# One packed key tile and a twelfth row buffer in a hybrid attention and expert block

### Which function is being tuned?

```python
qg = qb.reshape(b_, Q_BLOCK, ATTN_KV_HEADS, grp, HEAD_DIM)        # 2 key groups of 4 heads
s = jnp.einsum('bqhgd,bqkhd->bqhgk', qg, k_sel) * (HEAD_DIM ** -0.5)
...
q = (xb @ w_q).reshape(PEER_TOKEN_BLOCK, PEER_HEADS, 2, PEER_HALF)
s = jnp.einsum('thid,hikd->thik', q, sub_keys)
sv, si = lax.top_k(s, PEER_TOPK)
...                                                               # 8 heads x 16 experts a token
u_sel = jnp.take(u, eidx, axis=0)
act = jax.nn.gelu(jnp.einsum('thkd,td->thk', u_sel, xb), approximate=False) * g
v_sel = jnp.take(v, eidx, axis=0)
return jnp.einsum('thk,thkd->td', act, v_sel)
```

### What does the change do?

The keys of group 0 and group 1 used to lie in two tiles, each with its 64 features twice, once per half of the partitions; now they lie in one tile, group 0 in the lower and group 1 in the upper half. So that a query head meets its group in its own half, ScalarE copies the queries in another order (head h beside head h+4). The projection's rotary step has 2 heads fewer (20 of 22, or 12 of 14 in the first two blocks), one 128x128 transpose and some copies per block are gone. The freed 4 KB per partition are a twelfth row buffer. The first 48 u rows use buffers 6 to 11 instead of 7 to 10. Some tiles of block 0's mixer that lay in the fourth part of `KV` lie in the new buffer.

```diff
@@ -43,7 +43,7 @@
 TAKEN = -3e38
 LOW = -2e38
 
-RING = 11
+RING = 12
 GR = 8
 PAIRS = SLOTS // 2
 SHORT = TOPK // P
@@ -54,7 +54,7 @@
 FOLD_GAP = 6
 LEAD = 1.14
 EARLY = 48
-FIRST_ROW, FEW_ROWS = 7, 4
+FIRST_ROW, FEW_ROWS = 6, 6
 
 
 
@@ -284,9 +284,9 @@
         A2 = sb("A2", D)
         B2 = sb("B2", D)
         P2 = sb("P2", D)
-        KV = sb("KV", 4 * SEQ)
-        k0T, k1T, kiT = (KV[:, i * SEQ:(i + 1) * SEQ] for i in range(3))
-        vv = grid(KV[:, 3 * SEQ:4 * SEQ], NB)
+        KV = sb("KV", 3 * SEQ)
+        kT, kiT = KV[:, 0:SEQ], KV[:, SEQ:2 * SEQ]
+        vv = grid(KV[:, 2 * SEQ:3 * SEQ], NB)
         keysT = grid(sb("keysT", HEADS * P), HEADS)
         W = sb("W", 16384 + 7168)
         w_in_sb = grid(W[:, 0:KC * D_IN], KC)
@@ -335,27 +335,28 @@
         b_row = KV[0:1, 0:2 * D]
         late_buf = [ring[:, 6400 + i * D:6400 + (i + 1) * D] for i in range(2)]
         late_acc = [B2, h2c, B2, h2c]
-        keys_raw = grid(KV[:, 3072:4096], HEADS)
+        keys_raw = grid(KV[:, 2048:3072], HEADS)
         cosT, sinT = diags[:, 0:256], diags[:, 256:512]
         ang, ang2 = ring[:, 10240:10496], ring[:, 10496:10752]
         modrow = ring[:, 8448:9472]
 
         hT = grid(ring[:, 0:D], KC)
         stag = ring[:, D:D + 2560]
-        raw = ring[:, 3584:4992]
-        rot = ring[:, 4992:6400]
+        raw = ring[:, 3584:4864]
+        rot = ring[:, 4864:6144]
         rtmp = mix[:, 0:704]
 
-        kv4 = grid(KV, 4)
-        eqT = grid(kv4[:, 0, 512:1024], 4)
-        ezs, eat, essd = (kv4[:, i, 512:1024] for i in (1, 2, 3))
+        kv3 = grid(KV, 3)
+        eqT = grid(kv3[:, 0, 512:1024], 4)
+        ezs = kv3[:, 1, 512:1024]
+        eat, essd = ring[:, 11264:11776], ring[:, 11776:12288]
         eSC, exdt, exw = P2, P2[:, 0:512], P2[:, 512:1024]
         ePT = eL = x1c
         ecv = grid(ring[:, 8448:9472], CT)
         ebtok, ecbm, eyy = ring[:, 8448:8704], grid(ring[:, 8704:8960], 2), ring[:, 8960:9472]
         egh, eyt = grid(ring[:, 9472:10496], HEADS), ring[:, 9472:9984]
         extok, esmall = ring[:, 10496:11008], ring[:, 11008:11056]
-        emixT, eotmp = kv4[:, 0:2, 512:1024], kv4[:, 2:4, 512:1024]
+        emixT, eotmp = kv3[:, 0:2, 512:1024], grid(ring[:, 11264:12288], 2)
         wbuf = [ring[:, 8448 + i * D:8448 + (i + 1) * D] for i in range(2)]
         eh2T = eqpT = grid(ring[:, 6400:7424], KC)
         eqp = ecand = ring[:, 7424:8448]
@@ -908,21 +909,20 @@
                 weave.upto(10 * b)
                 a_rope.wait(act, b, 0)
                 a_proj.wait(act, b, 2)
-                sc.copy(raw[:, 0:512], bank(2))
+                sc.copy(raw[:, 0:512].rearrange("p (i a d) -> p a i d", a=2, d=HD),
+                        bank(2).rearrange("p (a i d) -> p a i d", a=2, d=HD))
                 weave.upto(10 * b + 1)
                 a_proj.wait(act, b, 3)
-                kk = bank(3)[:, 0:128].rearrange("p (g d) -> p g d", g=2)
-                for twice in range(2):
-                    sc.copy(raw[:, 512:768].rearrange("p (g t d) -> p g t d", g=2, t=2)[:, :, twice, :], kk)
+                sc.copy(raw[:, 512:640], bank(3)[:, 0:128])
                 if not few_keys(b):
-                    sc.copy(raw[:, 896:1152], bank(3)[:, 256:512])
+                    sc.copy(raw[:, 768:1024], bank(3)[:, 256:512])
                 sc.copy(vv[:, b, :], bank(3)[:, 128:256])
                 weave.upto(10 * b + 2)
                 a_proj.wait(act, b, 4)
                 if not few_keys(b):
-                    sc.copy(raw[:, 1152:1408], bank(4)[:, 0:256])
+                    sc.copy(raw[:, 1024:1280], bank(4)[:, 0:256])
                 for twice in range(2):
-                    sc.copy(raw[:, 768 + 64 * twice:832 + 64 * twice], bank(4)[:, 256:320])
+                    sc.copy(raw[:, 640 + 64 * twice:704 + 64 * twice], bank(4)[:, 256:320])
                 sc.copy(grid(dtwi, NB)[:, b, :], bank(4)[:, 320:336]).then_inc(a_raw.sem, 1)
                 weave.upto(10 * b + 3)
                 if b == 0:
@@ -937,8 +937,8 @@
                 sc.copy(stag[:, 0:512] if b else eqT.rearrange("p a n -> p (a n)"), bank(2))
                 if not few_keys(b):
                     sc.copy(stag[:, 512:1024], bank(3))
-                for i, kT in enumerate((k0T, k1T, kiT)):
-                    last = sc.copy(grid(kT, NB)[:, b, :], bank(4)[:, i * P:(i + 1) * P])
+                for i, keys in enumerate((kT, kiT)):
+                    last = sc.copy(grid(keys, NB)[:, b, :], bank(4)[:, i * P:(i + 1) * P])
                 last.then_inc(a_rot.sem, 1)
 
             act.wait_ge(s_mod, 1)
@@ -1123,9 +1123,8 @@
                 a_rot.wait(pe, 1, 0)
                 pe.wait_ge(s_mod, 2)
                 for h in range(HEADS):
-                    half = slice(h % 2 * HD, h % 2 * HD + HD)
-                    at = h % 2 * 4 + h // 2
-                    last = te.matmul(pair[:, at * P:(at + 1) * P], eqT[half, h // 2, :], (k0T, k1T)[h // 4][half, 0:P],
+                    half = slice(h // 4 * HD, h // 4 * HD + HD)
+                    last = te.matmul(pair[:, h * P:(h + 1) * P], eqT[half, h % 4, :], kT[half, 0:P],
                                      start=True, stop=True)
                 last.then_inc(e_scores, 1)
                 yield 12
@@ -1152,8 +1151,7 @@
                 pe.wait_ge(e_tok, 1)
                 yield 20
                 for h in range(HEADS):
-                    at = h % 2 * 4 + h // 2
-                    last = te.matmul(pair[:, at * HD:(at + 1) * HD], grid(ePT, HEADS)[:, at, :],
+                    last = te.matmul(pair[:, h * HD:(h + 1) * HD], grid(ePT, HEADS)[:, h, :],
                                      vv[:, 0, h // 4 * HD:(h // 4 + 1) * HD], start=True, stop=True)
                 last.then_inc(e_av, 1)
                 yield 21
@@ -1260,8 +1258,8 @@
                     pe.wait_ge(s_mod, 2 * b + 1)
                 turn(bank(2), rot, 4)
                 if not few_keys(b):
-                    turn(bank(3), rot[:, 896:1408], 4)
-                turn(bank(4), rot[:, 512:896], 3).then_inc(a_rps.sem, 1)
+                    turn(bank(3), rot[:, 768:1280], 4)
+                turn(bank(4), rot[:, 512:768], 2).then_inc(a_rps.sem, 1)
 
             pe.wait_ge(s_mod, 1)
             pe.wait_ge(s_keysT, 1)
@@ -1335,10 +1333,9 @@
                         sread.wait(pe, b, h)
                     elif nb > SHORT:
                         relu.wait(pe, b, HEADS)
-                    half = slice(h % 2 * HD, h % 2 * HD + HD)
-                    kT = (k0T, k1T)[h // 4]
+                    half = slice(h // 4 * HD, h // 4 * HD + HD)
                     for part in wide_steps:
-                        last = te.matmul(SB[:, part], qT[half, h // 2, :], kT[half, part], start=True, stop=True)
+                        last = te.matmul(SB[:, part], qT[half, h % 4, :], kT[half, part], start=True, stop=True)
                     last.then_inc(sps.sem, 1)
 
                 cuts = turns(nb)
@@ -1624,7 +1621,7 @@
                     weave.upto(10 * b + i)
                 a_raw.wait(vec, b, 1)
                 a_rps.wait(vec, b, 0)
-                heads = 14 if few_keys(b) else 22
+                heads = 12 if few_keys(b) else 20
                 r3, o3 = (grid(tile[:, 0:heads * HD], heads) for tile in (raw, rot))
                 t3 = grid(rtmp[:, 0:heads * HALF], heads)
                 cos = over_first(grid(cosT, NB)[:, b, :], heads)
@@ -1737,11 +1734,8 @@
                 add_late(2, 1, 2)
                 yield 20
                 vec.wait_ge(e_av, 1)
-                even_odd = eat.rearrange("p (i s d) -> p s i d", s=2, d=HD)
-                for i in range(2):
-                    last = ve.tensor_tensor(even_odd[:, i], grid(pair[:, i * 256:(i + 1) * 256], 4),
-                                            over_last(rsums[:, i * 4:(i + 1) * 4], HD), ALU.mult)
-                last.then_inc(e_attn, 1)
+                ve.tensor_tensor(grid(eat, HEADS), grid(pair[:, 0:512], HEADS), over_last(rsums, HD), ALU.mult)\
+                    .then_inc(e_attn, 1)
                 add_late(2, 3, 4)
                 yield 21
                 for g in range(2):
```

### What does the profiler show before the change?

How to read it: one execution, slowest core, us unless ns; L and a number is a source line. 1 busy time by engine, 2 the same in 40 slices (tenths; PEclk the granted TensorE clock), 3 DMA queues, 4 the chain that set the end, 5 groups by cost and what they waited for, 6 DMA issues and landing times.

```text
span 3718.4 us, 39825 instructions
## 1 busy us (share of the span) xinstructions
PE 2457.8 (66%) x13292; PEld 1108.8 (30%) x13292; DVE 2451.0 (66%) x5312; ACT 758.0 (20%) x1911; POOL 2365.5 (64%) x2146
## 2 busy tenths in 40 slices
PE   7889926755685657655765667665865667655556
PEld 4665622312241213321331224221431224311111
DVE  2632656577757795788667876789677886744441
ACT  1211102112221222121311222121311222111111
POOL 1000146677757776777677776777577776777775
PEclk9999967877687777777687767787678877767788
DMA  7432289899979998999889997999789997899998
GB/s 267 156 128 74 84 321 341 281 350 336 349 266 375 353 379 279 348 366 358 323 299 364 343 345 264 355 357 350 275 303 360 336 348 257 329 351 407 397 407 339
DMA packets 328279, 1163.60 MB, mean 313 GB/s; under 512 B 38021, under 2 KB 46213, under 8 KB 326153
## 3 DMA queue, kind: packets, MB, share of 16 engines
q0 software_dynamic: 299008, 1088.06, 79.7%
q1 hardware_dynamic: 29066, 72.98, 5.5%
HBM read 1147.54 MB, written 13.37 MB: 312 GB/s over the span
## 4 chain that ended last, share of the span: by engine, by line
PE 32%; DMA 18%; issue 17%; DVE 14%; POOL 14%; ACT 4%; POOLq 0%; ACTq 0%; DVEq 0%
POOL ring L777 14%; DMA ring<-in_peer_v,idxv 10%; PE ps L1419 10%; DMA ring<-in_peer_u,idxu 6%; DVE ring L1686 5%; PE ps L1240 4%; PE ps L1393 3%; PE ps L1381 3%; PE ps L1341 2%; PE ps L1079 2%; PE ps L1355 2%; PE ps L1249 1%; PE ps L1330 1%; PE ps L1099 1%; PE ps L1400 1%
## 5 line engine op out<-in xcount | busy, mean ns | idle before, releaser
L1419 PE MATMUL ps<-ring,diags 64*64 64x512 f32 x8192 | 1387.0, 809 | 1000.4 <-DMA ring<-in_peer_v,idxv 814.0
L1686 DVE CUSTOM_DVE_ANT_0 ring<-ring,HX 128x1024 f32<-128x1024 f32 x1024 | 1237.6, 1222 | 549.4 <-DMA ring<-in_peer_u,idxu 542.7
L777 POOL DMA_INDIRECT ring<-in_peer_u,idxu x1024 | 1148.5, 1122 | 501.3 <-issue 280.1
L777 POOL DMA_INDIRECT ring<-in_peer_v,idxv x1024 | 1175.9, 1148 | 393.6 <-issue 292.5
L1419 PEld LDWEIGHTS ps<-ring,diags 64*64 64x64 f32 x8192 | 370.1, 169 | 1934.8 <-issue 1558.0
L1059 ACT ACTIVATE diags<-ident,wgt 128x64 f32<-128x64 f32 x1024 | 282.5, 338 | 749.6 <-PE ps L1419 737.2
L1240 PE MATMUL ps<-W,ring 128*128 128x512 f32 (+4 forms) x640 | 210.2, 483 | 9.9 <-ACT ring L843 9.9
L1881 DVE MAX8 mx<-W 128x8 f32<-128x384 f32 (+5 forms) x192 | 171.3, 892 | 3.5
L1884 DVE MATCH_REPLACE8 W<-mx,W 128x384 f32<-128x384 f32 (+5 forms) x192 | 168.1, 876 | 0.0
L738 POOL DMA_DIRECT2D HX<-in_x x7 | 3.7, 534 | 249.5 <-DVE HX L1554 249.5
L1900 DVE CUSTOM_DVE_ANT_0 W<-ps,W 128x256 f32<-128x256 f32 (+6 forms) x56 | 46.2, 825 | 163.5 <-PE ps L1341 163.3
(11 more groups left out here) (380 smaller groups left out, 2174.3 us busy)
## 6 DMA issues: line engine op xcount, KB each, us to landing
ring<-in_w_ada SPq DMA_DIRECT2D x32, 512.0 KB, 4.2
ring<-in_peer_u,idxu POOLq DMA_INDIRECT x1024
ring<-in_peer_v,idxv POOLq DMA_INDIRECT x1024
spill<-ring SPq DMA_DIRECT2D x7, 1280.0 KB, 4.5
ring<-in_w_ada SPq DMA_DIRECT2D x8, 1024.0 KB, 5.5
W<-spill SPq DMA_DIRECT2D x14, 512.0 KB, 6.2
W<-in_w_in SPq DMA_DIRECT2D x3, 2048.0 KB, 14.7
HX<-in_x POOLq DMA_DIRECT2D x9, 512.0 KB, 4.5
```

Of the source, the lines that this page charges most:

```text
L777: pool.indirect_dma_start(out=buf, out_offset=None, in_=table[0], in_offset=bass.IndirectOffsetOnAxis(ap=index[:, n:n + 1], axis=0)).then_ ...
L1419: last = te.matmul(dst[outs, cols], diag[(n + m) % GR][half, :], bufs[m][half, cols], start=(n == 0), stop=(n == SLOTS - 2))
L1686: ve.tensor_tensor_reduce(buf, buf, h2c, 1.0, 0.0, ALU.mult, ALU.add, dots[:, n:n + 1]).then_inc(dot.sem, 1)
```

### What were the times without the change?

| | |
|---|---|
| median of 3 runs | 3730.07 us (3710.29 to 3736.34) |
| the profiled execution | 3720.15 us, span 3718.4 us |
| PE, DVE, ACT, POOL busy | 66%, 66%, 20%, 64% of the span |
| DMA queue of the gathers | 1088.06 MB, 79.7% of 16 engines' span |
| gathers on POOL, 1024 of u and 1024 of v | 1148.5 and 1175.9 us busy, mean 1122 and 1148 ns |
| PE waiting for v rows | 814.0 us |
| DVE waiting for u rows | 542.7 us |
| chain that ended last | PE 32%, DMA 18%, issue 17%, DVE 14%, POOL 14% |
| granted TensorE clock, mean | 0.789 |

### What was predicted before the run?

The prediction took the expert stages to be bound by their gathers. From 3730 us it took off 35 (twelfth buffer), 12 (early buffers) and 2 (projections), giving 3681 us, range 3640 to 3722.

### Did it help?

The edit saved 0.89% of the run time.

The kernel took 3694.32 us (median of 8 runs, 3682.28 to 3704.38) against 3730.82 us before (8 runs): a ratio of 0.9911, 95% interval 0.9889 to 0.9932, so 36.5 us or 0.9% faster. The profiled execution has a span of 3691.9 us, 26.5 us less than before.

What follows compares the result with a forecast made beforehand.

Steps and rivals of the forecast that it cites:

- the twelfth row buffer: Expert stages: one more gather goes out in each stop of GpSimd, shortening it by about 1.4 us; 35 us saved.
- six instead of four early buffers: First 48 rows: six buffers replace four, so part of GpSimd's waits for a free buffer goes; 12 us saved.
- the shorter projections: Projections: shorter rotary step, transpose and copies save perhaps 2 us, as the projections are mostly TensorE's.
- 45 stops and 63 us: Expert stages: some 5 to 8 stops in each of seven stages, 63 us at most; a little over half taken.
- GpSimd's 47.6 us of waits: First 48 rows: GpSimd's time without a free buffer behind dot products, which can't all go.
- the cap it used: First 48 rows: the same bytes at 385 GB/s instead of 336 save 13% of some 110 us, about 14 us.
- The way to the other side: Gathers limited by DMA rate; deeper queue slows spilled blocks' loads and weights the mixer awaits: 3745 us; chance 0.04 for slower.

### Why was the prediction right in its total and wrong in its largest term?

The prediction took 35 us off for the twelfth row buffer, 12 us for six instead of four early buffers and 2 us for the shorter projections, and said 3681 us. The kernel took 3694.32 us against 3730.82, 0.9% less: inside the range of 3640 to 3722, but just under the 1% above which it put a chance of 0.62; the 0.34 for within 1% came true. The range is wide enough to hold either half of the change alone (3720.96 us with the six early buffers, 3716.85 with the twelfth one), so that the total lies in it says little of the terms.

**The cause of the gain.** Two things, of about the same size, and both are buffers. With the new key tiles and the six early buffers, but 11 for the later rows, the kernel is 0.26% faster than before (0.09 to 0.43%); with the twelfth later buffer, but four early ones, 0.35% (0.17 to 0.54%); with the key tiles alone 0.07% slower (0.27% slower to 0.12% faster), so not distinct from nothing. Multiplied, the two give 0.9939, and both together measured 0.9911 (0.9889 to 0.9932). The difference is within the intervals; whether the two also help each other stays open. In time the early buffers are worth 10 us alone and 20 us beside the twelfth, the twelfth 13 us alone and 23 us beside the early ones. TensorE's clock is a small part of it at most: the mean granted clock of the changed kernel's executions is 0.793 against 0.790, and over 29 executions of the kernel before 0.001 more went with about 1 us less (over 13 others with no change), which makes an estimate of at most 3 of the 36.5 us.

**The twelfth buffer: right mechanism, a term too large.** The prediction said that each stop of GpSimd for want of a buffer gets shorter by one gather, counted 45 stops and 63 us, and took 35. The mechanism is there: with nine, ten, 11 and 12 buffers (six early ones in each) the kernel took 3801.04, 3740.27, 3720.96 and 3694.32 us, while GpSimd's waits for a buffer went from 408.4 over 361.9 and 333.4 to 294.3 us. The term that failed is the share of the 63 us: the 13 to 23 us measured are 21 to 37% of it, and the prediction took 56%. It isn't the count that was off. Though it was guessed from two stops, of 8.01 and 6.80 us, the trace of the kernel before has 51 stops of more than 1.4 us behind 559 us, where the first 48 rows are through (and 113 of at most 0.35 us, which leave no room for a gather). Off is what a stop is worth: 13 to 23 us over 51 stops are 0.25 to 0.45 us each, not the 0.8 us that 35 us over 45 stops make, nor a whole gather. By the times at which GpSimd begins each block's gathers, most of it was gained in the expert stages of blocks 3 to 5: with four early buffers the twelfth one's lead is 1.1 us at the start of block 3 and 16.8 us at that of block 6, with six early ones 9.6 and 23.3 us, one pair of traces each. Why the other stages gained less was not isolated.

**The early buffers: right size at the end, by another way, and so in part by luck.** The prediction took GpSimd's 47.6 us of waits and let the transfers' rate cap what can go, at 385 GB/s: 14 us, of which it took 12. When GpSimd asked for the first v row the lead was larger, 21.75 us, and the cap it used was passed: 408 GB/s between 500 and 550 us. Its 336 GB/s for that stretch before was a mean, of 234 GB/s up to 520 us and 402 or more behind it, and the room was in the first part. It missed that VectorE's dot products stand in one program with the last rotary step of the projections. With four buffers TensorE waited 14.17 us for that step, with six 1.94 us, and so the 8 MB of `w_out` and `peer_w_q`, which need the projections' end, went out 15.93 us earlier (515.79 to 499.86), of which 13.46 us go with the early buffers alone (513.77 us with the new key tiles and the old buffers, 500.31 with six early buffers added, in traces that differ by 1.6 us before the first gather). Behind them the transfers run at about 410 GB/s before and after, so what comes next keeps about the lead that those loads have: TensorE's first v pair came 15.0 us earlier (571.24 to 556.24), no longer 21.75. With 7 of these 8 MB left out, in one run of the kernel with six early and 11 later buffers, the first v pair came another 12.6 us earlier. In the mixer of block 1 behind it, where the DMA share drops (0.77 between 600 and 700 us before, 0.73 after), the lead shrank to 11.79 us at the first gather of block 1. What takes these last 3 us was not isolated. Nor was what happens to the early lead later: with six early and 11 later buffers it was 9.3 us at block 1 against the kernel before and 0.3 us at block 3 in the one trace of each, while the medians of many executions differ by 7 to 10 us. It is not always lost: the 12.6 us that the missing 7 MB gave were 14.0 us at the end of that pair of traces.

**The key layout: no gain.** The prediction gave it 2 us, as the projections are TensorE's; the copies start 0.36 us earlier, and the ratio with this part alone is 1.0007.

**The way to the other side did not come.** It was that rows issued earlier land no earlier and slow the mixer's loads, for 3745 us. A part of it is there: of the first 48 rows, those that VectorE had to wait for took a median of 6.5 us from issue to dot product before (35 rows) and 10.9 us after (26 rows). But each added buffer from nine to 12 made the kernel faster.

**A reading that would have misled.** From the traces of before and after alone, the waits behind TensorE look unchanged (206.1 and 210.7 us), and the twelfth buffer useless. The kernel with the old buffers and the new key tiles, as fast as before within 0.2%, had 217.0 us of these waits and 114.8 behind dot products, 22.1 us more in all than before. Sums of waits from one trace each differ by as much as the effect that was looked for. The same two traces read by where each block starts do show a gain in the expert stages: the lead is 9.82 us at block 3 and 23.61 us at block 5.

### What carries over to other kernels?

When buffers are added to a ring, the loss of removing one or two tells more than a count of stops: here the tenth was worth 58 us and the 11th and 12th about 20 each, while the 51 stops of more than one gather's time gave 13 to 23 us. Compare where the stages start as well as the sums of waits. Look at what stands in program order behind the consumer's wait: the early buffers paid partly by letting the end of the projections, and the 8 MB of loads behind it, go earlier. A lead won ahead of a stretch where the transfers are saturated was kept here only as far as the other transfers of that stretch moved with it: 21.75 us became 15.0 us, where the weights had moved by 15.93 us.

### What did the runs show of the hardware?

The time of a gather on GpSimd is not that of its data. One takes 0.94 us on GpSimd at the least. In the kernel with six early and 11 later buffers, the rows of the 11 gathers between 450 and 600 us whose landing the trace holds came a median of 7.6 us after the issue (5.6 to 14.4). The four of 13.0 to 14.4 us are those issued between 505 and 555 us, while 8 MB of weights were loading; with 7 MB of them left out, two gathers in that stretch landed after 5.7 and 7.0 us. The Trainium skill, "Perfetto Trace Analysis", section "DMA Instruction — SWDGE (GPSIMD)", says that the profiler's end for such a transfer is the end of descriptor generation and not of the data's movement; the trace agrees, by 0.94 against 7.6 us.

Gathers that GpSimd issues and weights that SyncE issues shared one rate of 402 to 410 GB/s (in stretches of 20 us) from 520 to 580 us, at a DMA share of 1.02 to 1.03, before and after. The Trainium skill, "DMA: Bandwidth & Descriptors", section "Issuing engines are not separate DMA queues", says that transfers run on the same 16 engines and interleave whichever engine started them; the trace agrees: with the weights cut from 8 to 1 MB, GpSimd began 31 instead of 26 instructions in the 50 us from 500 on.
